# Third key slab in the place of a used modulation tile, queries transposed as doubled heads, key low parts moved, other score banks

## What was changed

- k2 leaves the ring. It is loaded into the space of the modulation tile ada3 once that tile has been used (the space is that of key heads 4 and 5 later); the other slabs behind it move up one slot.
- ScalarE makes the high parts of qi0, qi1 and qi2 between the last hidden tiles and not behind them, so that GpSimd can make their low parts then; k2's high part follows qi3.
- On TensorE the head weights' matmuls come before the indexer queries, and all of k2's first half comes after the transposes. Queries are copied with each head twice side by side, and eight transposes replace four, so that the copies to high and low parts are two on 128 partitions, where they were four on 64.
- VectorE makes the low part of k0's second half after the norm, and those of k1 after the first count. k3 on TensorE, which uses k1's bank, now waits for that.
- Score banks are `ps_m` and `ps_l[0]`, before `ps_l[0]` and `ps_p`.

```diff
-STREAM = (["k0", "k1"] + [f"qi{i}" for i in range(4)] + ["k2", "k3"]
+STREAM = (["k0", "k1"] + [f"qi{i}" for i in range(4)] + ["k3"]
...
+        _, k2_raw, k2_hi = region(("before_k2", [P, 4 * S], F32), ("k2_raw", [P, SLAB], F32), ("k2_hi", [P, SLAB], F32R))
+        _, k2_lo = region(("before_k2_lo", [P, 4 * S], F32), ("k2_lo", [P, SLAB], F32R))
...
         def bank_of_score(i):
-            return ps_p[:] if i % 2 else in_halves(ps_l[:, 0, :])
+            return in_halves(ps_l[:, 0, :]) if i % 2 else ps_m[:]
...
+            sp.wait_ge(mod_made, 2 * 4)
+            sp.dma_start(k2_raw[:], w_k2).then_inc(k2_in, 16)
...
             for kt in range(1, KT):
                 hidden_high(kt)
-            for i in range(4):
-                slab_high(f"qi{i}")
+                if kt == 5:
+                    slab_high("qi0")
+                if kt == 6:
+                    slab_high("qi1")
+                    slab_high("qi2")
+            slab_high("qi3")
+            slab_high("k2")
...
             def turned_high(dst, src, done):
-                for e in range(2):
-                    for half in range(2):
-                        A.activation(dst[rows_of(half), :, e, 0, :], pairs(src[rows_of(e), :]), ACT.Copy).then_inc(done, 1)
+                for half in range(2):
+                    A.activation(dst[:, 2 * half:2 * half + 2, :, 0, :], two_pairs(src, half), ACT.Copy).then_inc(done, 1)
...
-            A.activation(qi_raw[:], ps_m[:, 0, :], ACT.Copy).then_inc(qi_copied, 1)
+            A.activation(doubled(qi_raw[:]), groups(ps_m[:, 0, :]).unsqueeze(2).to_broadcast([P, HEADS, 2, HD]),
+                         ACT.Copy).then_inc(qi_copied, 1)
...
-            keys_low(0)
+            keys_low(0, 0, 1)
...
-            turned_low(qi2, ps_m[:, 1, :], qi_high, qi_low, 0, 1)
+            dve.wait_ge(wi_mm, 1)
+            link(V.tensor_scalar(w_parts[:], ps_m[:, 1, 0:2 * HEADS], IDX_SCALE, None, ALU.mult))
+            V.tensor_reduce(w_idx[:], w_parts[:].rearrange("p (c h) -> p h c", c=2), axis=mybir.AxisListType.X,
+                            op=ALU.add).then_inc(wi_taken, 1)
+            keys_low(0, 1, 2)
...
-            turned_low(qi2, ps_m[:, 1, :], qi_high, qi_low, 1, 2)
             dve.wait_ge(ki_high, 1)
             V.tensor_tensor(ki_s[HD:P, :], k_tmp[HD:P, :], ki_s[HD:P, :].bitcast(F32), ALU.subtract).then_inc(ki_low, 1)
-            keys_low(1)
-            dve.wait_ge(wi_mm, 1)
-            V.tensor_reduce(w_parts[:], ps_m[:, 0, 0:2 * HEADS].rearrange("p (c h) -> p h c", c=2),
-                            axis=mybir.AxisListType.X, op=ALU.add).then_inc(wi_taken, 1)
+            turned_low(qi2, ps_m, qi_high, qi_low)
             dve.wait_ge(wi_taken, 1)
-            link(V.tensor_scalar(w_idx[:], w_parts[:], IDX_SCALE, None, ALU.mult))
...
-            between = {2: [(keys_low, 2)], 3: [(value_low, 0)], 8: [(keys_low, 3)], 10: [(gate_z, 0)],
+            between = {0: [(keys_low, 1)], 2: [(keys_low, 2)], 3: [(value_low, 0)], 8: [(keys_low, 3)], 10: [(gate_z, 0)],
...
+            def turn_heads(src, done):
+                for h in range(HEADS):
+                    last = T.transpose(ps_m[:, h // 4, h % 4 * P:(h % 4 + 1) * P],
+                                       src[:, h // 4, h % 4 * P:(h % 4 + 1) * P], ident[:])
+                last.then_inc(done, 1)
...
             for i in range(HEADS):
-                if i == 1:
-                    pe.wait_ge(k_low, 4)
...
+            pe.wait_ge(relu_done, HEADS - 1)
             values(0)
-            pe.wait_ge(relu_done, HEADS)
+            pe.wait_ge(k_low, 4)
             keys_half(3, 0)
...
-                    turn(ps_m[:, 0, :], q_raw).then_inc(q_turned, 1)
+                    turn_heads(q_raw, q_turned)
```

More of the change, by code:

```diff
@@ L57, with build @@
 PLACE = {n: i for i, n in enumerate(STREAM)}
-SPLIT = {n: i for i, n in enumerate(n for n in STREAM if n[0] != "g")}
-def build(nc, xt, xo, vecs, core, w_ki, w_ada, w_v, stream, gate_bias, fgain_in, out):
+SPLIT = {n: i for i, n in enumerate(n for n in STREAM[:6] + ["k2"] + STREAM[6:] if n[0] != "g")}
+def build(nc, xt, xo, vecs, core, w_ki, w_ada, w_v, w_k2, stream, gate_bias, fgain_in, out):
     with ExitStack() as ctx:
@@ L117, in build @@
         (r_all,) = region(("r_all", [P, S], F32))
-        (qi_raw,) = region(("qi_raw", [P, HALF], F32))
+        (qi_raw,) = region(("qi_raw", [P, S], F32))
         over, c_b = region(("over", [P, S], BF16), ("c_b", [P, HALF], F32))
@@ L146, in build @@
         tiny = sb("tiny", [P, HEADS], F32)
-        w_parts = sb("w_parts", [P, HEADS], F32)
+        w_parts = sb("w_parts", [P, 2 * HEADS], F32)
         fin = sb("fin", [P, 8], F32)
@@ L159, in build @@
         score2 = score[:].rearrange("p (h n) -> p h n", h=2)
-        q_raw, conv_t, u, y_a = row(late_a, 0), row(late_a, 1), row(late_a, 2, CT * CW), row(late_a, 3)
+        q_raw = rows2(late_a, 0)
+        conv_t, u, y_a = row(late_a, 1), row(late_a, 2, CT * CW), row(late_a, 3)
         y_sq, y_c, o_raw, tap_out = row(late_a, 0), row(late_a, 4), row(late_a, 5), late_a[:, 3, HALF:HALF + P]
@@ L175, in build @@
         w_loaded = [sem(f"w_loaded{i}") for i in range(SLOTS)]
+        k2_in = sem("k2_in")
         late_in = sem("late_in")
@@ L271, in loaded @@
         def loaded(name):
+            if name == "k2":
+                return k2_in, 16
             i = PLACE[name]
@@ L277, in part @@
             form = "p (k n) -> p k n" if shape else None
-            slab = ring[:, PLACE[name] % SLOTS, :]
+            if name == "k2":
+                slab = (k2_raw if ring is ring_raw else k2_hi if ring is ring_hi else k2_lo)[:]
+            else:
+                slab = ring[:, PLACE[name] % SLOTS, :]
             return slab.rearrange(form, **shape) if form else slab
@@ L306, in pairs, with doubled, two_pairs @@
             return t.rearrange("p (g n) -> p g n", g=PAIRS)
+        def doubled(t):
+            return t.rearrange("p (g c n) -> p g c n", c=2, n=HD)
+        def two_pairs(t, half):
+            return t[:, half, :].rearrange("p (g e n) -> p g e n", g=2, e=2)
         def groups(t):
@@ L349, in _ @@
                 sp.dma_start(wv_raw[:, 2 * i:2 * i + 2, :], w_v[:, 2 * i:2 * i + 2, :]).then_inc(v_in[i], 16)
-            for name in STREAM[PLACE["k2"]:]:
+            for name in STREAM[PLACE["k3"]:]:
                 if name == "g0":
@@ L517, in _ @@
             keys_high(1)
-            slab_high("k2")
             act.wait_ge(ki_var, 1)
@@ L521, in _ @@
             act.wait_ge(w_used, SPLIT["qi3"] + 1)
-            A.activation(qi_raw[:], ps_m[:, 0, :], ACT.Copy).then_inc(qi_copied, 1)
+            A.activation(doubled(qi_raw[:]), groups(ps_m[:, 0, :]).unsqueeze(2).to_broadcast([P, HEADS, 2, HD]),
+                         ACT.Copy).then_inc(qi_copied, 1)
             act.wait_ge(qi_turned, 1)
-            turned_high(qi2, ps_m[:, 1, :], qi_high)
+            turned_high(qi2, ps_m, qi_high)
             values_weight_high(0)
@@ L603, in _ @@
             act.wait_ge(q_turned, 1)
-            turned_high(q2, ps_m[:, 0, :], q_high)
+            turned_high(q2, ps_m, q_high)
             conv_copy(0)
@@ L720, in _, with keys_low, turned_low @@
             hidden_low(KT - 1)
-            def keys_low(c):
-                dve.wait_ge(k_high, 2 * c + 2)
-                for e in range(2):
+            def keys_low(c, first=0, last=2):
+                for e in range(first, last):
+                    dve.wait_ge(k_high, 2 * c + e + 1)
                     V.tensor_tensor(key_view(c, e, False), bank_of_k(c)[rows_of(e), :, :],
                                     key_view(c, e, True).bitcast(F32), ALU.subtract).then_inc(k_low, 1)
[L728 to L733, removed]
-            keys_low(0)
+            def turned_low(dst, src, high, done):
+                for half in range(2):
+                    dve.wait_ge(high, half + 1)
+                    two = slice(2 * half, 2 * half + 2)
+                    V.tensor_tensor(dst[:, two, :, 1, :], two_pairs(src, half), dst[:, two, :, 0, :].bitcast(F32),
+                                    ALU.subtract).then_inc(done, 1)
+            keys_low(0, 0, 1)
             dve.wait_ge(ki_tok, 1)
@@ L757, in _ @@
                             ALU.add).then_inc(ki_made, 1)
-            turned_low(qi2, ps_m[:, 1, :], qi_high, qi_low, 1, 2)
             dve.wait_ge(ki_high, 1)
             V.tensor_tensor(ki_s[HD:P, :], k_tmp[HD:P, :], ki_s[HD:P, :].bitcast(F32), ALU.subtract).then_inc(ki_low, 1)
-            keys_low(1)
-            dve.wait_ge(wi_mm, 1)
-            V.tensor_reduce(w_parts[:], ps_m[:, 0, 0:2 * HEADS].rearrange("p (c h) -> p h c", c=2),
-                            axis=mybir.AxisListType.X, op=ALU.add).then_inc(wi_taken, 1)
+            turned_low(qi2, ps_m, qi_high, qi_low)
             dve.wait_ge(wi_taken, 1)
-            link(V.tensor_scalar(w_idx[:], w_parts[:], IDX_SCALE, None, ALU.mult))
             dve.wait_ge(const_done, 1)
-            dve.wait_ge(qi_low, 4)
```

(50 more changed lines are left out.)

## What the kernel has to compute

```python
mod = silu(c) @ w_ada + b_ada                       # shift, scale, gate
h = rmsnorm(x) * (1 + scale) + shift                # 1024 x 1024
cb, cc, cx, cz, q, k, v, az, qi, ki, wi = split(h @ w_in)
conv = cb * causal_dwconv3(cc * cx)
ki = layernorm(ki, idx_k_gain, idx_k_bias)          # 64 wide
score = sum_h (wi_h * idx_scale) * relu(qi_h . ki)  # 8 heads of 64
sel = top 256 of the causal score
attn = softmax(q . k[sel] / 8 - slope * dist) @ v[sel]
y = group_rmsnorm([conv, attn]) * gain * silu([cz, az])
out = rmsnorm(x + gate * (y @ w_out)) * final_gain
```

## The kernel as it stood

| what | value |
|---|---|
| time, median of 3 (lowest to highest) | 284.92 us (282.63 to 285.88) |
| time of the profiled execution, span of its slowest core | 282.81 us, 281.0 us |
| spans of the eight cores | 273.3 to 281.0 us |
| busy: PE, DVE, ACT, POOL | 85%, 82%, 47%, 51% of the span |
| chain that ended last: DVE, PE, DMA, issue, ACT, POOL | 51%, 36%, 4%, 4%, 3%, 1% |
| granted clock: cores 2 and 3, the others | 0.857 and 0.851, 0.918 to 0.935 |

### Its profile

One profiled execution on the slowest core, in us unless ns is written; L12 is line 12 of the kernel. 1 busy time (PEld: TensorE's weight loads), 2 busy tenths in 40 slices (PEclk: granted clock), 3 DMA queues, 4 the chain that ended last, 5 costly groups with the idle time before them and its releaser, 6 DMA issues.

```text
span 281.0 us, 3027 instructions; the slowest of 8 cores (273.3 to 281.0 us)
## 1 busy us (share of the span) xinstructions
PE 239.3 (85%) x1072; PEld 194.3 (69%) x1072; DVE 230.1 (82%) x349; ACT 133.2 (47%) x175; POOL 142.9 (51%) x128
## 2 busy tenths in 40 slices
PE   1994059878989969999998999999959999898990
PEld 1641047656867748888877888888859979787870
DVE  2007999996398999999699999999998769999745
ACT  2673152226738549501830624235434298597622
POOL 8202330003933944930880795639967568943330
PEclk9999559999999888888888888888857888689997
DMA  5999999506781001003803644089324774000441
GB/s 97 310 349 328 349 338 338 181 0 169 243 263 75 0 0 47 30 0 130 243 0 89 213 143 156 2 234 320 115 76 148 216 208 181 0 0 1 131 171 75
DMA packets 11075, 41.94 MB, mean 149 GB/s; under 512 B 1458, under 2 KB 1458, under 8 KB 10036
## 3 DMA queue, kind: packets, MB, share of 16 engines
q1 hardware_dynamic: 11060, 41.75, 46.8%
HBM read 41.22 MB, written 0.52 MB: 149 GB/s over the span
## 4 chain that ended last, share of the span: by engine, by line
DVE 51%; PE 36%; DMA 4%; issue 4%; ACT 3%; POOL 1%; DVEq 0%; SPq 0%; ACTq 0%
DVE over L807 10%; DVE cand L811 7%; DVE ada L695 6%; PE ps_p L966 5%; DVE x_in L700 3%; DMA ring_raw<-stream 3%; PE ps_m L1177 3%; DVE h_both L705 3%; PE ps_l L1148 3%; DVE score L775 2%; PE ps_m L1070 2%; PE ps_l L1025 2%; DVE k_s L725 2%; DVE v_s L781 2%; PE ps_p L975 2%
## 5 line engine op out<-in xcount | busy, mean ns | idle before, releaser
L396 POOL TENSOR_TENSOR ring_lo<-ring_raw,ring_hi 128x1024 fp32r<-128x1024 f32 x40 | 98.4, 2484 | 86.8 <-ACT ring_hi L482 86.8
L482 ACT ACTIVATE ring_hi<-ring_raw 128x1024 fp32r<-128x1024 f32 x40 | 41.5, 1053 | 37.7 <-DMA ring_raw<-stream 37.5
L807 DVE TENSOR_SCALAR_CACHE_REDUCE over<-score,cand 128x1024 bf16<-128x1024 f32 x32 | 40.9, 1277 | 0.8
L1070 PE MATMUL ps_l<-wv_hi,h_both 128*128 128x512 f32 x96 | 34.1, 433 | 0.0
L695 DVE CUSTOM_DVE_ANT_0 ada<-ada,ps_m,vec 128x1024 f32<-128x1024 f32 x16 | 19.7, 1269 | 16.6 <-DMA ada<-w_ada 16.6
L1070 PEld LDWEIGHTS ps_l<-wv_hi,h_both 128*128 128x128 f32 x96 | 21.0, 218 | 4.2
L811 DVE SCALAR_TENSOR_TENSOR cand<-miss,bits,cand 128x1 int32<-128x1 int32 x32 | 22.3, 698 | 1.1
L984 PE MATMUL ps_l<-h_both,wki_cat 128*128 128x512 f32 x16 | 7.4, 464 | 17.6 <-DVE h_both L705 17.6
L487 ACT ACTIVATE h_both<-x_in,mod 128x1024 fp32r<-128x1024 f32 x8 | 9.2, 1148 | 27.3 <-DVE x_in L700 27.3
L1070 PE MATMUL ps_l<-wv_lo,h_both 128*128 128x512 f32 x48 | 20.8, 433 | 0.0
L984 PEld LDWEIGHTS ps_l<-h_both,wki_cat 128*128 128x128 f32 x16 | 3.2, 202 | 21.0 <-issue 14.7
(11 more groups left out here) (205 smaller groups left out, 624.2 us busy)
## 6 DMA issues: line engine op xcount, KB each, us to landing
ring_raw<-stream SPq DMA_DIRECT2D x48, 512.0 KB, 5.8
ada<-w_ada SPq DMA_DIRECT2D x8, 1024.0 KB, 26.2
x_in<-xt SPq DMA_DIRECT2D x8, 512.0 KB, 10.2
wv_raw<-w_v SPq DMA_DIRECT2D x4, 512.0 KB, 7.1
late_b<-xo SPq DMA_DIRECT2D x1, 512.0 KB, 6.2
late_b<-final_gain SPq DMA_DIRECT2D x1, 512.0 KB, 7.5
out<-late_a SPq DMA_DIRECT2D x2, 256.0 KB, 2.2
wki_raw<-w_ki SPq DMA_DIRECT2D x1, 288.0 KB, 16.1
```

What stands on the lines that cost most here:

```text
L396: G.tensor_tensor(part(ring_lo, name), part(ring_raw, name), part(ring_hi, name).bitcast(F32), ALU.subtract).then_inc(w_low, 1)
L482: A.activation(part(ring_hi, name), part(ring_raw, name), ACT.Copy).then_inc(w_high, 1)
L807: link(V.tensor_scalar(over[:], score[:], cand[:, 0:1].bitcast(F32), 0.0, ALU.is_ge, ALU.add, accum_out=cnt[:, 0:1]))
L1070: ins = T.matmul(dst, h[:, kt, tok], w[:, kt, :], start=(i == 0), stop=(i == 3 * KT - 1))
```

## Timing with the edit

Change in run time: +2.6%.

The changed kernel took 291.34 us (290.1 to 292.72), the kernel before beside it 285.4 us: a ratio of 1.0259 with a 95% interval of 1.0173 to 1.0346. It is slower, by more than was forecast. The profiled execution took 290.88 us; its slowest core, core 2, had a span of 289.1 us.

The account below looks back on a forecast made before the run. Bound: the chain from hidden tiles through the indexer's key and queries to the first score, then VectorE's counts. Leaving k3 0 to 2.6 us later plus end costs gave about +1.2 to +3.8, taken as +1.7: 286.6 us, range 282.5 to 290.0.

Parts of the forecast that it names:

- the estimate that the indexer's key would be complete 2 to 4.4 us later: Last hidden tiles: VectorE operations with both sources in SBUF wait beside GpSimd's early low parts, 2 to 4.4 us more.
- the first score was to come about 2.4 us earlier: Before the first weighted score: k2's load out, k1's low parts moved behind the first count, heads doubled; about 2.4 us earlier.
- the first score, put at -0.4 to +2 us: First weighted score on VectorE, at 95.91 us before: gain of 2.4 us against GpSimd delay of 2 to 4.4 us.
- The move of k1's low parts was counted as 2.48 us off the path: VectorE, before the first weighted score: k1's low parts, 2.48 us, move behind the first count.
- That they would cost their time behind the first count: VectorE, behind the first count: k1's low parts still cost 2.48 us, and k3 on TensorE waits for them.
- VectorE was to leave k3's low parts 0 to 2.6 us later: VectorE's end of k3's low parts, after the first score and k1's low parts: 0 to 2.6 us later.
- a wait of 2.19 us for k3's keys: VectorE at 135.71 us in the kernel before: the 2.19 us wait for k3's own keys stays or grows.
- The rest of the sum: At the end: doubled queries cost 0.7 us on VectorE, four more transposes some 0.5 us, as four took 1.12.

Follow-up runs that it names:

- both moves undone: The changed kernel with the high parts of qi0 to qi2 back behind the last hidden tile and k1's low parts before the weighted score: 284.65 us, ratio 0.9991.

## Review

### Why the prediction was wrong

The single figure forecast, 286.6 us, lay on the right side, but the largest chance, 0.45, was for a change within 1%, and 0.35 for slower by over 1%; the range ended at 290.0 us, and the kernel took 291.34.

The main cause of the measured outcome is that ScalarE's earlier high parts let GpSimd subtract the low parts of the queries' weights from 58 us on, while VectorE was still making the last hidden tiles, and the two engines' operations waited for each other. Shown three ways: that move alone, made in the kernel before, took 290.33 us against 283.2 (ratio 1.0245), as much as the whole change (1.0259); the changed kernel with that move undone had its last hidden tile at 67.8 us and its first weighted score at 94.1, as early as before or earlier (67.8 and 95.4); and the changed kernel with one wait more, which keeps GpSimd back until the last hidden low part, took 284.48 us against 285.05 (ratio 1.0003).

- The step that failed is the estimate that the indexer's key would be complete 2 to 4.4 us later, because VectorE's last hidden tiles wait for GpSimd. It was complete 6.3 us later: TensorE began to transpose it at 80.2 us and not at 74.0 (medians over the cores, as are the times below where no core is named). The mechanism was right, and so was the size as far as VectorE goes: VectorE's last two operations that scale hidden tiles (x_in) took 2.18 us each and not 1.28, the last two low parts (h_both) 6.68 us together and not 2.59, and TensorE began the last hidden tile but one at 70.5 us and not at 66.5, 4.0 us later. But from there to the complete key it needed 9.7 us in place of 7.4. These 2.3 us the estimate put at nothing, without a reason.
- They are the price of TensorE's clock. While TensorE waited 3.86 us for the hidden tiles its granted clock fell to 0.50, and the matmuls that followed came every 0.43 us in place of 0.23. On the slowest core that is 12 of the 16 matmuls of one tile, from 70.92 to 76.20, 5.3 us in place of 2.8: about 2.5 us. The clock was 0.50 to 0.68 between 70 and 75 us on all eight cores of the changed kernel and also on all eight with the move alone; it was 1.00 on all eight before and with the wait on GpSimd. The Trainium skill ("TensorE: Matmul & The Clock Gate", "Wait — 56ns, not 53.3ns?") gives 426.7 and 215.7 ns from one 512-column matmul to the next at the two clocks. The trace agrees at the lower one and has about 0.01 us more, 0.23 us, at the higher. With 16 empty matmuls in the idle time the clock held on six cores, which needed 7.3 to 7.4 us again from that tile to the complete key, and the median first score came 1.3 us earlier; but the kernel took 291.56 us, since two cores fell to 0.81. So what the clock alone costs the whole kernel is not settled.
- Without that delay the first score was to come about 2.4 us earlier. The way from the complete key to the first score did become shorter, but by 1.4 us (20.0 us in place of 21.4, and 20.0 again with GpSimd kept back). So the first score, put at -0.4 to +2 us, moved by 6.3 less 1.4, +4.9 us (95.4 to 100.2).
- The move of k1's low parts was counted as 2.48 us off the path in front of the first score. It was not: in the changed kernel VectorE waits 2.50 us for that score anyway. With k1's low parts put back in front of it, and nothing else changed, the first score still came at 100.2. That they would cost their time behind the first count was right.
- VectorE was to leave k3's low parts 0 to 2.6 us later, with a wait of 2.19 us for k3's keys that stays or grows. It left them 6.2 us later (144.7 and 138.4), 4.9 of them from the first score; that wait had been on one of the eight cores only, and in the changed kernel one core waits, 0.77 us.
- The rest of the sum held in outline. With GpSimd kept back, the first score comes 1.1 us earlier than before (94.2 and 95.4), yet k3's low parts are done at 138.6 and 138.4: k1's 2.48 us stand in between, at 113.91 on the slowest core. At the end eight transposes took 1.97 us on the slowest core where four took 1.12. That k2 no longer waits for a slot, and that the heads' copies are two and not four, brings nothing that shows in the time: with the wait on GpSimd, and with both moves undone (ratio 0.9991), the kernel is where it was before.

### What to carry to other kernels

Work that is moved into the idle time of a side engine was not free here, because operations of the engine that sets the pace were held up by it. Look in the trace for operations that are longer where the side engine works, and reckon with a delay at every one of them for as long as the side engine has work queued. Where a delay leaves TensorE idle, price what follows at the lower clock as well: here that was 2.3 us on top of 4.0. And before an operation is counted as taken off the path, see whether the engine will only wait in its place.

### What the runs showed of the hardware

- A VectorE operation of 128x1024 with both sources in SBUF took 1.28 us alone and 2.18 to 3.39 us beside GpSimd's subtractions; one with a source in PSUM kept 1.27 us beside them (the modulation at 64.19 us). An operation that began in the middle of GpSimd's ended 1.09 us after it. From 64.08 us on, when GpSimd had one subtraction queued behind another, each of the three VectorE operations left with two SBUF sources was held up, and GpSimd's own went from 2.40 to 3.0 us each (9.01 for three). The Trainium skill ("SBUF — State Buffer", "SBUF: two separate sides") says that a VectorE operation with two SBUF inputs and a GpSimd operation that reads SBUF lock the ports they share for a whole instruction, and that the one which starts later is blocked fully. The trace agrees, with these numbers.
- Small operations were held up too: one of 128x1 with two SBUF sources, in the counts, took 0.22 us alone and 2.28 us at 141.02, while GpSimd subtracted from 140.89 to 143.28. These operations add up to much the same in both kernels (medians of 23.7 us before and 24.0), so they are not the difference.
- An idle time of 3.86 us on TensorE, in a stretch where it is otherwise busy, was followed by about 5 us at a granted clock of 0.50; idle times of 0.9 us in the same loop before were not. Between these the runs differ: after 1.75 us core 0 of the changed kernel had matmuls every 0.43 us from 64.46 to 67.44, after 1.78 us core 2 had none such. And with both moves undone the clock fell on core 0 at about 77.5 us with no idle time in the 10 us in front. So no length of idle time can be read from these runs at which the clock falls.
- In five of the eight profiled executions the slowest core had a mean clock of 0.82 to 0.85, and which cores these were changed from execution to execution; the medians over eight cores of one execution told the kernels apart more plainly than single spans.
